# Two-block transformer on one core: latent attention's scores as three single-pass products, the experts' rows joined by TensorE, tokens placed by running sums

### What is the reference?

```python
def hier_moe(h, w_rg, b_rg, w_re, b_re, w_gate, w_up, w_down):
    p_group = jax.nn.softmax((h @ w_rg + b_rg).astype(f32), -1)
    g_idx = jnp.argmax(p_group, -1)
    g_prob = jnp.max(p_group, -1)
    e_logits = (h @ w_re + b_re).astype(f32).reshape(bsz, s, N_GROUPS_MOE, EXPERTS_PER_GROUP)
    e_in_group = jnp.take_along_axis(e_logits, g_idx[..., None, None], axis=2)[..., 0, :]
    top_logits, top_idx = lax.top_k(e_in_group, TOP_K_IN_GROUP)
    top_w = jax.nn.softmax(top_logits, -1) * g_prob[..., None]
    ...
        y = y + gates[..., e:e + 1] * (hid @ w_down[e])

# end of the first block
    x = layer_norm(ALPHA * x + ffn, ln2_g[l], ln2_b[l])

# latent attention, in both layers of the second block
    q = (rms_norm(c_q, q_norm) @ w_uq).reshape(B, S, MLA_HEADS, MLA_NOPE + MLA_ROPE)
    q_pe = apply_rope_2(q[..., MLA_NOPE:], cos_r, sin_r)
    kv = (rms_norm(c_kv, kv_norm) @ w_ukv).reshape(B, S, MLA_HEADS, MLA_NOPE + MLA_V)
    k_pe = apply_rope_2(k_rope[:, :, None, :], cos_r, sin_r)[:, :, 0]
    s = (jnp.einsum('bqhd,bkhd->bhqk', qn, k_nope)
         + jnp.einsum('bqhd,bkd->bhqk', qp, k_pe)).astype(jnp.float32) * scale
    p = jax.nn.softmax(s, axis=-1).astype(v.dtype)
    return jnp.einsum('bhqk,bkhd->bqhd', p, v)
```

### Which lines change?

Four parts of the program change. In `latent_heads` ScalarE copies each half of each head's queries and keys to fp32r (the high part) and VectorE subtracts that from the float32 value (the low part); `attend_latent` forms each score as high*high + high*low + low*high in one PSUM bank. In `route_one` the first of equal values is found by a falling weight and a maximum in place of a chain over four columns, the constants of the next stage are loaded meanwhile, and the transfers of the first three experts' raw weights are issued there. In `place_tokens` additions in a row become two running-sum instructions, the one-hot matrices become fp32r and are made in quarters, and the experts of the blocks are worked out behind them. In `combine_norm` the two gathered rows of a tile are weighted and summed by TensorE, as products with diagonal matrices that ScalarE makes from the weights; VectorE adds the residual in one instruction, there are eight places for gathered rows in place of four, gathers do not wait for the constants, and VectorE adds the shift of tiles 3, 6 and 7. The core of the diff:

```diff
@@ -565,8 +565,10 @@
                 if n >= 2:
                     pe.wait_ge(probs_ready, n - 1)
                 for b in range(2):
-                    nc.tensor.matmul(ps[:, 2 * (n % 2) + b, :], q[0:MLA_D, h, tile(t)], k[0:MLA_D, h, tile(b, HALF)],
-                                     start=True, stop=True).then_inc(scores_full, 1)
+                    for x, (left, right) in enumerate(((0, 0), (0, 1), (1, 0))):
+                        last = nc.tensor.matmul(ps[:, 2 * (n % 2) + b, :], q[left][0:MLA_D, h, tile(t)],
+                                                k[right][0:MLA_D, h, tile(b, HALF)], start=(x == 0), stop=(x == 2))
+                    last.then_inc(scores_full, 1)
 
             def values(p):
@@ route_one @@
+        def _(sp):
+            for e in range(RAW_SLOTS):
+                sp.dma_start(raw[:, e, :], A["expert_units_1"][e]).then_inc(A["raw_in"][e], 16)
+
         @block.scalar
         def _(act):
...
 
+        @block.gpsimd
+        def _(pool):
+            for j in range(4):
+                nc.gpsimd.memset(falling[:, :, j], float(4 - j)).then_inc(falling_ready, 1)
...
                 chain.step(nc.vector.tensor_tensor(out[:, :, :], values, spread(top, [P, T, 4]), ALU.is_equal))
-                chain.step(nc.vector.tensor_scalar(free[:, :], out[:, :, 0], -1.0, 1.0, ALU.mult, ALU.add))
-                for j in range(1, 4):
-                    chain.step(nc.vector.tensor_tensor(out[:, :, j], out[:, :, j], free[:, :], ALU.mult))
-                    if j < 3:
-                        chain.step(nc.vector.tensor_tensor(free[:, :], free[:, :], out[:, :, j], ALU.subtract))
-
+                fall = falling[:, :, :].broadcast_to([P, T, 4])
+                chain.step(nc.vector.tensor_tensor(out[:, :, :], out[:, :, :], fall, ALU.mult))
+                chain.step(nc.vector.tensor_reduce(top_of[:, :], out[:, :, :], AX.X, ALU.max))
+                chain.step(nc.vector.tensor_tensor(out[:, :, :], fall, spread(top_of[:, :], [P, T, 4]), ALU.is_equal))
+
+            dve.wait_ge(falling_ready, 4)
...
@@ place_tokens @@
-            nc.tensor.matmul(ps[:, 0, 0:T * E], upto[:, :], flat(both[:, :, :]), start=True, stop=True)\
+            nc.tensor.matmul(ps[:, 0, 0:T * E], onwards[:, :], flat(both[:, :, :]), start=True, stop=True)\
                 .then_inc(sums_full, 1)
             nc.tensor.matmul(ps[:, 1, 0:T * E], ones[:, :], flat(both[:, :, :]), start=True, stop=True)\
                 .then_inc(sums_full, 1)
-            pe.wait_ge(onehots_ready, 1)
             for n in range(2 * T):
-                last = nc.tensor.matmul(ps[:, 2, 0:BLOCKS], hot_slot[:, n, :], hot_block[:, n, :], start=(n == 0),
+                if n % QUARTER == 0:
+                    pe.wait_ge(onehots_ready, n // QUARTER + 1)
+                last = nc.tensor.matmul(ps[:, 2, 0:WIDE], hot_slot[:, n, :], hot_token[:, n // T, n % T, :], start=(n == 0),
                                         stop=(n == 2 * T - 1))
             last.then_inc(tokens_full, 1)
...
+            tt(both[:, :, :].rearrange("p e t -> p t e"), picked[:, 0, :, :], picked[:, 1, :, :], ALU.add).then_inc(counted_ready, 1)
             dve.wait_ge(counted_ready, 1)
-            dve.wait_ge(consts_in, 64)
+            dve.wait_ge(rows_ready, 2)
             dve.wait_ge(sums_full, 2)
-            inclusive = ps[:, 0, 0:T * E].rearrange("p (t e) -> p t e", t=T)
-            totals = ps[:, 1, 0:T * E].rearrange("p (t e) -> p t e", t=T)
-            chain.step(nc.vector.memset(before[:, 0, :], 0.0))
-            for t in range(1, T):
-                chain.step(tt(before[:, t, :], before[:, t - 1, :], totals[:, t - 1, :], ALU.add))
-            chain.step(tt(n_e[:, :], before[:, T - 1, :], totals[:, T - 1, :], ALU.add))
-            chain.step(tt(pos[:, :, :], inclusive, both[:, :, :], ALU.subtract))
-            chain.step(tt(pos[:, :, :], pos[:, :, :], before[:, :, :], ALU.add))
-
-            chain.step(tt(over[:, :, :], spread(n_e[:, :], [P, E, 8]), eights[:, :].unsqueeze(1).broadcast_to([P, E, 8]),
+            from_here = ps[:, 0, 0:T * E].rearrange("p (e t) -> p e t", t=T)
+            chain.step(nc.vector.tensor_tensor_scan(flat(so_far[:, :, :]), flat(inside[:, :, :]), ps[:, 1, 0:T * E], 0.0,
+                                                    ALU.mult, ALU.add))
+            n_e = so_far[:, :, T - 1]
+            chain.step(tt(pos[:, :, :].rearrange("p t e -> p e t"), so_far[:, :, :], from_here, ALU.subtract))
+            chain.step(tt(over[:, :, :], spread(n_e, [P, E, 8]), eights[:, :].unsqueeze(1).broadcast_to([P, E, 8]),
                           ALU.is_gt))
             chain.step(nc.vector.tensor_reduce(blocks[:, :], over[:, :, :], AX.X, ALU.add))
-            chain.step(nc.vector.tensor_copy(ends[:, 0:1], blocks[:, 0:1]))
-            for e in range(1, E):
-                chain.step(tt(ends[:, e:e + 1], ends[:, e - 1:e], blocks[:, e:e + 1], ALU.add))
+            chain.step(nc.vector.tensor_tensor_scan(ends[:, :], blocks[:, :], blocks[:, :], 0.0, ALU.add, ALU.max))
             chain.step(tt(starts[:, :], ends[:, :], blocks[:, :], ALU.subtract))
...
-            chain.step(tt(hot_slot[:, :, :], count[:, :].unsqueeze(1).broadcast_to([P, 2 * T, P]),
-                          spread(within[:, :], [P, 2 * T, P]), ALU.is_equal))
-            chain.step(tt(hot_block[:, :, :], count[:, 0:BLOCKS].unsqueeze(1).broadcast_to([P, 2 * T, BLOCKS]),
-                          spread(blk[:, :], [P, 2 * T, BLOCKS]), ALU.is_equal))
+            chain.step(tt(hot_block[:, :, :, :].rearrange("p n t b -> p (n t) b"),
+                          count[:, 0:WIDE].unsqueeze(1).broadcast_to([P, 2 * T, WIDE]),
+                          spread(blk[:, :], [P, 2 * T, WIDE]), ALU.is_equal))
             for n in range(2):
-                ins = tt(hot_block[:, n * T:(n + 1) * T, :], hot_block[:, n * T:(n + 1) * T, :],
-                         spread(token[:, :], [P, T, BLOCKS]), ALU.mult)
-                if n == 0:
-                    chain.step(ins)
-            ins.then_inc(onehots_ready, 1)
+                tt(hot_token[:, n, :, :], hot_block[:, n, :, :], spread(token[:, :], [P, T, WIDE]), ALU.mult)
+            for n in range(4):
+                some = slice(n * QUARTER, (n + 1) * QUARTER)
+                tt(hot_slot[:, some, :], count[:, :].unsqueeze(1).broadcast_to([P, QUARTER, P]),
+                   spread(within[:, some], [P, QUARTER, P]), ALU.is_equal).then_inc(onehots_ready, 1)
+            chain.step(tt(past[:, :, :], spread(count[:, 0:BLOCKS], [P, BLOCKS, E]),
+                          ends[:, :].unsqueeze(1).broadcast_to([P, BLOCKS, E]), ALU.is_ge))
+            chain.step(nc.vector.tensor_reduce(expert[:, :], past[:, :, 0:E - 1], AX.X, ALU.add))
+            nc.vector.tensor_copy(block_expert[:, :], expert[:, :])
+            nc.vector.tensor_copy(expert_ends[:, :], ends[:, :])
...
@@ combine_norm @@
-def combine_norm(book, A, slots, weights, rows, gain, shift, stats, after):
+def combine_norm(book, ps, A, ident, slots, weights, rows, gain, shift, stats, after):
+
 
     nc = book.nc
-    with ExitStack() as ctx, Stage(book, "scaled", "added", "consts_in", "moments", "roots", "inverses", "dve_steps",
-                                   "gained", "divided", "shifted", "stored") as (
-            block, scaled, added, consts_in, moments, roots, inverses, steps, gained, divided, shifted, stored):
-        part = ctx.enter_context(nc.sbuf_tensor("part", [P, 4, D], F32))
+    PLACES, BANKS, BY_DVE = 8, 4, (3, 6, 7)
...
-            pool.wait_ge(consts_in, 32)
             for n in range(2 * T):
-
-                if n >= 4:
-                    pool.wait_ge(added, n - 3)
-                pool.indirect_dma_start(part[:, n % 4, :], None, A["expert_out"],
+                if n >= PLACES:
+                    pool.wait_ge(mixed_full, (n - PLACES) // 2 + 1)
+                pool.indirect_dma_start(part[:, n % PLACES, :], None, A["expert_out"],
                                         bass.IndirectOffsetOnAxis(ap=slots[:, n % 2, n // 2:n // 2 + 1], axis=0))\
-                    .then_inc(came_in[n % 4], 16)
-                if n % 2 and n >= 7:
-                    add_shift(n // 2 - 3)
-            for t in range(T - 3, T):
+                    .then_inc(came_in[n % PLACES], 16)
+            pool.wait_ge(shift_in, 16)
+            for t in by_pool:
                 add_shift(t)
...
+            for n in range(2 * T):
+                nc.scalar.activation(diagonal[:, n, :], ident[:, :], ACT.Copy,
+                                     scale=weights[:, n % 2, n // 2:n // 2 + 1]).then_inc(diagonal_ready, 1)
...
+        @block.tensor
+        def _(pe):
+            keep_busy(nc, ps[:, 7, 0:P], ident, 30)
+            for t in range(T):
+                if t >= BANKS:
+                    pe.wait_ge(summed, t - BANKS + 1)
+                for n in (2 * t, 2 * t + 1):
+                    pe.wait_ge(diagonal_ready, n + 1)
```

(168 more changed lines are left out.)

23 lines of the change are left out of this document (9 added, 14 removed).

### Where does the old version spend its time?

How to read it: one execution, slowest core, us unless ns; L and a number is a source line. 1 busy time by engine, 2 the same in 40 slices (tenths; PEclk the granted TensorE clock), 3 DMA queues, 4 the chain that set the end, 5 groups by cost and what they waited for, 6 DMA issues and landing times. The chain is left out here.

```text
span 3903.6 us, 54426 instructions
## 1 busy us (share of the span) xinstructions
PE 3484.6 (89%) x18514; PEld 2596.8 (67%) x18514; DVE 2633.7 (67%) x4362; ACT 2047.5 (52%) x3302; POOL 381.4 (10%) x300
## 2 busy tenths in 40 slices
PE   7998989599919999999599999799999995999996
PEld 4444558477718855668488888688556685888884
DVE  1896764588853175664699999631756646999996
ACT  1672451288732165553377777421645532777774
POOL 0002100022141001000011111010010000111110
PEclk9899899699959999999799999899999997999998
DMA  3100002477252110003499999621100034999997
GB/s 115 46 1 3 1 21 100 178 292 296 96 205 73 33 29 23 28 1 125 180 368 393 381 381 383 236 70 33 29 23 28 1 120 181 367 388 382 381 386 275
DMA packets 122029, 649.26 MB, mean 166 GB/s; under 512 B 14064, under 2 KB 22512, under 8 KB 69872
## 3 DMA queue, kind: packets, MB, share of 16 engines
q1 hardware_dynamic: 101392, 572.36, 37.8%
q0 software_dynamic: 15984, 58.20, 5.2%
q10 hardware_dynamic: 4464, 16.25, 1.0%
HBM read 584.38 MB, written 62.39 MB: 166 GB/s over the span
## 5 line engine op out<-in xcount | busy, mean ns | idle before, releaser
L3262 DVE TENSOR_TENSOR low_ring<-mix,high_ring 128x2048 fp32r<-128x2048 f32 x256 | 576.9, 2285 | 41.3 <-ACT high_ring L3211 41.3
L3211 ACT ACTIVATE high_ring<-mix 128x2048 fp32r<-128x2048 f32 x256 | 477.1, 1931 | 80.3 <-PEq L125 80.3
L3150 PE MATMUL ps<-high_ring,x_high 128*128 128x512 f32 x1024 | 408.6, 399 | 10.8 <-DVE low_ring L3262 7.1
L3151 PE MATMUL ps<-low_ring,x_high 128*128 128x512 f32 x1024 | 400.0, 391 | 0.0
L3152 PE MATMUL ps<-high_ring,x_low 128*128 128x512 f32 x1024 | 399.9, 391 | 0.0
L3262 DVE TENSOR_TENSOR low_ring<-more_raw,high_ring 128x2048 fp32r<-128x2048 f32 x128 | 290.3, 2287 | 24.3 <-ACT high_ring L3211 24.3
L3211 ACT ACTIVATE high_ring<-more_raw 128x2048 fp32r<-128x2048 f32 x128 | 246.3, 1924 | 0.0
L3150 PEld LDWEIGHTS ps<-high_ring,x_high 128*128 128x128 f32 x1024 | 192.3, 188 | 73.2 <-DVE low_ring L3262 19.6
L3152 PEld LDWEIGHTS ps<-high_ring,x_low 128*128 128x128 f32 x1024 | 192.3, 188 | 41.0
L3151 PEld LDWEIGHTS ps<-low_ring,x_high 128*128 128x128 f32 x1024 | 192.5, 188 | 37.6
L2717 DVE TENSOR_TENSOR w_unit_low<-mix,w_unit_high 128x1024 fp32r<-128x1024 f32 x32 | 40.9, 1289 | 245.7 <-ACT w_unit_high L2643 245.7
(11 more groups left out here) (495 smaller groups left out, 8124.7 us busy)
## 6 DMA issues: line engine op xcount, KB each, us to landing
mix<-in_expert_units SPq DMA_DIRECT2D x256, 1024.0 KB, 8.0
more_raw<-in_expert_units SPq DMA_DIRECT2D x128, 1024.0 KB, 8.6
raw_experts<-in_expert_units SPq DMA_DIRECT2D x16, 3072.0 KB, 11.5
expert_out<-out ACTq DMA_DIRECT2D x31, 512.0 KB, 2.8
mix<-in_w_turned SPq DMA_DIRECT2D x20, 512.0 KB, 3.7
qk_body<-residual SPq DMA_DIRECT2D x16, 512.0 KB, 8.0
qk_tail<-in_w_out SPq DMA_DIRECT2D x8, 1024.0 KB, 8.3
mix<-residual SPq DMA_DIRECT2D x16, 512.0 KB, 3.3
```

The lines of the kernel that those rows point to most:

```text
L3150: nc.tensor.matmul(ps[:, bank, :], left_high, high, start=first, stop=False)
L3151: nc.tensor.matmul(ps[:, bank, :], left_high, low, start=False, stop=False)
L3211: nc.scalar.activation(w_high[:, n % RING, :], raw[n % RAW_UNITS], ACT.Copy).then_inc(high_ready, 1)
L3262: nc.vector.tensor_tensor(w_low[:, n % RING, :], raw[n % RAW_UNITS], w_high[:, n % RING, :].bitcast(F32), ALU.subtract).then_inc(low_ready, 1)
```

### How long did it take before?

| | |
|---|---|
| median of 3 runs (lowest to highest) | 3905.65 us (3900.75 to 3908.73) |
| the profiled execution, its span | 3905.73 us, 3903.6 us |
| TensorE, VectorE, ScalarE, GpSimd busy | 89%, 67%, 52%, 10% |
| first layer, latent attention, 1569 to 1745 us: TensorE, VectorE, ScalarE busy; granted clock | 174.65, 113.14, 88.76 of 176.00 us; 1.00 |
| first layer, heads, 1500 to 1569 us: the same | 62.63, 26.69, 31.34 of 69.00 us; 0.98 |
| placing tokens, 725 to 756 us: the same | 8.26, 15.41, 0.00 of 31.00 us; 0.50 |
| joining the experts' rows, 1085 to 1145 us: the same, GpSimd | 0.00, 44.83, 18.30 of 60.00 us; 0.50; 39.93 |

### Faster or slower?

The edit saved 0.85% of the run time.

The changed kernel took 3874.1 us (median of four runs, 3868.9 to 3876.92), against 3904.56 us for the kernel before in the same session: a ratio of 0.9915, 95% interval 0.9904 to 0.9927. It is 30 us faster, where 48 us were forecast.

What follows compares the result with a forecast made beforehand. The prediction took latent attention to be bound by TensorE. Scores -33, splits +6, placing with routing -14 and combining -7 sum to -48 us, giving 3857 us, range 3840 to 3876.

Steps and rivals of the forecast that it cites:

- Scores, forecast 33 us less: Latent attention: three single-pass products take 0.68 us instead of about 0.85 us per float32 score, about 33 us less.
- the longer chain over maximum and exponential: Latent attention: the chain from score over maximum and exponential keeps several TensorE tasks between score and use.
- Splits in the heads' stage, forecast 6 us more: Making the heads: 24 ScalarE copies and 24 VectorE subtractions per layer add 3 us per layer, 6 in all.
- the tail of copies and subtractions: End of the heads' stage: the last six keys' subtractions can only follow the last copies; 3 us added per layer.
- Placing, forecast 14 us less: Placing tokens: shorter waits, running sums for 23 additions, experts behind one-hots; with 1.5 us in routing, about 14 us less.
- Joining, forecast 7 us less: Combining: one VectorE addition per tile instead of two, gathers not waiting for gain and shift; 7 us less.
- The half clock: Combining: float32 diagonal products start at half clock because TensorE had idled; no separate size given.

### Why was the prediction right in direction and range, and where its sum was off?

**The main cause of the outcome.** The kernel became 30 us faster, and the largest part of it is the attention's scores as three single-pass products in place of a float32 one: the attention fell from 169.6 to 154.6 us in both layers, 30 us together. With the splits kept but the scores put back to float32 the kernel took 3901.51 us, a ratio to the kernel before of 0.9988. That these 30 us equal the whole gain is chance, since the rest nearly cancels: gains of 15 us from placing the tokens and 7 us from joining the experts' rows, and losses of 15 us from the splits in the heads' stage and 5.6 us between the layers. -30 - 15 - 7 + 15 + 5.6 is -31.4 us, against 30.5 us measured. With the price of the splits taken off, the latent attention is worth about as much as the placing: with the whole of it put back alone the kernel took 3885.25 us, with routing and placing put back alone 3885.12 us, by the ratios some 11 and 13 us more than the changed kernel.

**Scores, forecast 33 us less: 30 us.** The reckoning was by pace: 0.85 us for a float32 product of 512 keys, 3 times 0.227 us for the split one. The trace has the products 0.23 us apart and a pair of steps at 6.66 us in place of 7.35 us. It also held that the longer chain over maximum and exponential stays hidden. The 3 us that are missing lie in the length of the pairs: in each layer the first two gained 0.32 us each, the later ones 0.66 us on the average, where 0.69 us were reckoned for all 24. The Trainium skill, FP8 and Floating Point Precision, section "TensorE Precision Notes", states that true FP32 makes four passes through the array; the trace agrees as far as the pace goes, with 0.427 us for each of the two records of a float32 product, near twice the 0.227 us of a single-pass one.

**Splits in the heads' stage, forecast 6 us more: 15 us.** This is the step that failed. A split is a rounded copy by ScalarE and a subtraction of it by VectorE; the forecast counted the subtractions at 0.69 us each, and only those left over at the end. In the second half of the tokens four of the keys' subtractions per layer take 1.75 to 1.77 us instead: GpSimd's cosine product is running when they are issued, and each ends 0.55 us after that product has ended. VectorE's round became 3.68 us where TensorE delivers a query every 2.57 us. With those GpSimd products left out every key subtraction took 0.68 to 0.69 us, and VectorE's second half fell from 25.05 to 21.26 us per layer: 3.8 of the 8 us in layer 1 (7 us in layer 2), which the forecast did not have. Over the same stretch the kernel before needed 18.6 us (first sine product at 1550.46, last instruction of the stage at 1569.1 us), so some 3 us are left for the tail of copies and subtractions, which is what was forecast; no run took the tail apart. The last 1 us is the slow start of the scores: TensorE had idled 7.75 us in place of 0.83 us and began at a granted clock of 0.50, and from the first product to the first exponential it took 3.91 us in place of 2.97 us. The Trainium skill, SBUF — State Buffer, section "Who interferes with whom", says that a DVE instruction with two SBUF inputs contends with a GpSimd instruction that reads SBUF, and that the order of issue decides which of the two is held up. The trace agrees: the subtraction issued behind the product took 1.76 us, and the product issued 0.22 us behind a query's subtraction took 1.59 us, where it takes 1.26 us alone. That VectorE and ScalarE are under half busy in this stage, as the forecast argued, says nothing of GpSimd, which here held VectorE up.

**Placing, forecast 14 us less: 15 us at the experts' first rows.** VectorE's wait for the sums fell from 4.26 to 1.42 us, scans of 0.42 and 0.19 us replaced 23 additions, and the 7.12 us wait for the token products vanished behind VectorE's other work. With routing and placing put back alone the kernel took 3885.12 us, and its experts began 15.5 us later and ended 15.2 us later than those of the changed kernel.

**Joining, forecast 7 us less: 7 us, by another sum.** That the sums agree is luck. The forecast named shorter additions on VectorE and gathers that no longer wait for the normalization's constants, less a start of the diagonal products at half clock and three shifts moved to VectorE, and gave most of these no figure. The half clock did not happen: the changed stage opens with 30 transposes on TensorE, over which the granted clock was 0.54, and behind them it ran 60 records, 30 products of 512 columns, in 25.99 us without a break, at a granted clock of 1.00 (1076 to 1105 us):

```profile
1078.94 25.99 PE L2482 MATMUL ps<-part,diagonal 128*128 128x512 f32 x60 [0.45 <-DMA part<-expert_out,slots]
...
1093.67 4.66 POOL L2442 TENSOR_TENSOR heads_out<-heads_out,ln_shift 128x1024 f32<-128x1024 f32 x2
...
1095.62 3.79 DVE L2499 SCALAR_TENSOR_TENSOR heads_out<-heads_out,mv_combine,ln_gain 128x1024 f32<-128x1024 f32 x1
```

(TensorE, GpSimd and VectorE in the joining, in the timeline of after.) Part of the gain was lost to the same meeting of engines: the multiplication of one tile by the normalization's gain took VectorE 3.79 us in place of 1.27 us, while GpSimd added the shift to two others. The largest term is the start of the gathers, which in the kernel before waited for the shift to land (GpSimd, before and then after):

```profile
1090.34 0.94 POOL L2435 DMA_INDIRECT part<-expert_out,slots  x1 [46.62 <-DMA ln_shift<-in_ln_b]
```

```profile
1069.54 0.94 POOL L2447 DMA_INDIRECT part<-expert_out,slots  x1 [40.50 <-POOLq L125]
```

They begin 3.7 us behind the experts' last output in place of 9.8 us, 6.1 us sooner. From the first gather to its end the stage took 52.5 us in place of 55.9 us, and 2.5 us were lost again at the start of layer 1. No run took this stage alone; its 7 us come from the two traces.

**Between the layers, forecast nothing: 5.6 us more.** It lies in a stretch whose code the change does not touch, from the first gather of layer 1's experts to the heads of layer 2. It was 950.4 us before, 956.0 us after, 952.5 us with the latent attention put back alone, 955.1 us with the scores put back to float32, 954.9 us without the cosine products of the second half, and 950.6 us with routing and placing put back. Two places hold most of it: a wait of TensorE for the rows of one block, which none of the other traces has, and its longer wait for the first rows of layer 2 (TensorE, after and then before):

```profile
2004.58 1.09 PE L3215 MATMUL ps<-ident,taken 128*128 128x128 f32 x8 [2.12 <-DMA taken<-normed,take_from]
...
2507.75 3.79 PE L2628 MATMUL ps<-ident,qk_body 128*128 128x128 f32 x16 [11.91 <-DVE qk_body L2777]
```

```profile
2530.94 3.79 PE L2597 MATMUL ps<-ident,qk_body 128*128 128x128 f32 x16 [8.06 <-DVE qk_body L2746]
```

The kernel with routing and placing put back, at 950.6 us, has the changed latent attention, and the one without it took 952.5 us, so the larger attention is not what makes it long. The later start of a layer goes with the new routing and placing, although they lie far ahead. From the end of the joining to the first product of layer 1's projection it was 23.1 us before and 23.7 us with routing and placing put back, but 25.3 to 25.6 us in the four kernels that have them new. From the last product of layer 1's experts to the first one of layer 2's projection it was 37.7 and 38.4 us, against 39.5 to 41.1 us. That is one trace of each kernel, and how the one brings about the other stays open.

### What carries over to other kernels?

Where TensorE bounds a stage of float32 products of 512 columns, as this attention, three single-pass products of high and low parts took a fifth less time (0.68 against 0.85 us), and the stage gained nearly all of it, 0.66 of 0.69 us in each pair of steps once it had filled. Look for the price of the split on the engines that make it: before counting a VectorE instruction with both inputs in SBUF at its usual length, see in the trace what GpSimd does at that moment, since here 0.69 us became 1.76. Look at the next stage too: TensorE, which waited 7.75 us for the last parts of the split, began the scores at half of its pace.

### What was not expected of the hardware?

The same output projection, untouched by any of the edits, took 137.7 us at a mean granted clock of 0.93 or 134.5 us at 0.96, in two of the kernels the shorter form in layer 1 and the longer in layer 2 of one execution. And one pair of a VectorE and a GpSimd instruction lost on both sides: 1.76 us for 0.69, 1.59 us for 1.26.
